# Hybrid attention step on eight cores: prompts' values summed, copied and stored in place, norm scaling priced off GpSimd, stores on semaphores of their own

## The chip, the cores and the metric

One Trainium2 chip, 8 cores, one program with different data on each. Each core works on two of the 16 prompts (512 tokens) and on one half of one of the four latent sequences (1024 own tokens); the other half's 1024 tokens are read for keys and values only. The metric is the device time of the slowest core in microseconds. Engines: TensorE (PE), VectorE (DVE), ScalarE (ACT), GpSimd (POOL, which also issues the casting loads) and SyncE (SP, which issues plain loads, stores and transposing DMAs).

## What is computed

The reference, cut to the part that matters here:

```python
h = modulate(y_p, norm1_w, sh1, sc1)             # RMS norm, scale, shift
z = h @ w_in                                     # q, k, v, u, g side by side
q = rms_norm(q, q_norm_w); k = rms_norm(k, k_norm_w)   # per 64-wide map
new_k.append(k); new_v.append(v)                 # prompts only: outputs state_k, state_v
att = diff_attention(q, k, v, lam, subln_w, lam_init)  # two softmax maps a head
sgu = spatial_gating(u, g, sgu_norm_w, w_s, b_s)
y = y + g1 * (concat([att, sgu]) @ w_o)
y = y + g2 * sq_relu_mlp(modulate(y, norm2_w, sh2, sc2), w_ff1, w_ff2)
```

Latent tokens go through the same steps with rotary keys and queries, and attend to all latent keys of their sequence and to 256 cached ones. The prompts' keys (after their norm) and values are outputs of their own, `sk` and `sv` on the core.

## The kernel before

The program is written by a planner, `Sched`. Python generators ("threads") post instructions with an estimated cost to a queue per engine; the planner runs a clock of its own, takes from each engine's queue by priority (a low number goes first), and writes the instructions out in that order. On the chip each engine then works strictly in that order and waits on semaphores only. So a wait that the planner did not foresee holds up everything behind it on that engine, and a change of a cost or of a planned event changes the order of later work. Constants such as `STORE_SLACK` (6 us) delay an event in the planner's clock, not on the chip. `pick` chooses the engine that would finish first by estimated queue and cost.

Tokens stand in tiles of 128: tiles 0 to 3 are prompts, 4 to 11 own latent tokens, 12 to 19 the other half. Heads are worked on in four pairs p, each with 256 columns of q, k and v.

The first projection, `proj0`, runs over 24 units (p, kind, t0), each with two token tiles and 256 columns: q and k of pair 0, v of pairs 0 and 1, for the twelve own tiles. Because the modulation comes in four blocks of input rows, it goes over all units four times (`b` = 0 to 3, eight matmuls a unit each time) and keeps partial sums in f32 tiles `acc1` (`ac_0v...` in the trace). From block 1 on the order is `VU` (value units) and then `KU` (key and query units). `kept_bank` adds each bank into its sum; at `b == 3`, for values, it forms the final sum. For latent tiles it goes straight to `VV` (bf16, used by attention). For prompts it goes to a staging tile `vf` of pool `outs[p]` (one tile each: `t2` for pair 0, `t3` for the others; `t` in the trace), is copied to `VV`, and stored to `sv`; the tile comes back when the store has landed. Keys and queries go on to `chain_qk` (norm, weights, rotation in `rope_in`, which uses `t1` and `t2`, then a transposing DMA to `KT` or `QT`). A prompt's key unit also forms its output in a tile `kf` of `outs[p]` and stores it to `sk`.

All stores of `sk` and `sv` carry the key "sk": one semaphore, and each waits, at its issue on SP, for the one before. Event `drained[key]` says that an `acc1` tile is free. The first four value sums lie where two input buffers `xt` go, the next eight (`VU[4:12]`) under `hO`, the normed and modulated other-half tiles: `half_free` lets group 12 (tiles 12 and 13) go when `VU[4:8]` are drained and group 14 when `VU[8:12]` are.

Other-half tiles come through `norm_x`: load, square sum on ScalarE, `scale` (L535) on the engine that `pick` names, then `late_group` transposes two tiles on TensorE (L465) and modulates them into `hO` on VectorE or ScalarE. `proj0` then does k and v of pair 0 on these groups, `late_v1` v of pair 1. The buffers for these loads are three, so tile 17's load waits for the scale of tile 14, and so on.

After that, `attention(0)` starts when `proj0` has ended, all `KU` units are drained and the transposes are in. It has priority over the projections of later pairs, which fill TensorE between its steps. L455 is the helper for matmuls, L465 for transposes, L488 for ScalarE, L510, L517 and L562 for VectorE.

Of the kernel before, what the change touches and what calls it, by code (L numbers as in the profile page):

```python
# [12 lines left out]
ALU = mybir.AluOpType  # L13
# [20 lines left out]
STORE_SLACK = 6000.0  # L34
# [82 lines left out]
class Sched:  # L117
# [416 lines left out]

    def scale(self, out, a, s):  # L535
        n = count(a)
        e = self.pick({"act": self.cact(n, 1), "dve": self.cdve((out, a), n, scal=1), "pool": 150 + 0.9 * n})
        if e == "act":
            return self.act(out, a, AF.Copy, scale=s)
        if e == "dve":  # L540
            return self.ts(out, a, s, None, ALU.mult)
        return self.post("pool", 150 + 0.9 * n, lambda: self.add(
            "pool", lambda e: e.tensor_scalar(out=out, in0=a, scalar1=s, scalar2=None, op0=ALU.mult), reads=[a, s], writes=[out]), LAT["pool"])  # L543

    def stt(self, out, a, s, b, op0, op1, accum=None):
# [61 lines left out]
def count(ap):  # L607
    return int(np.prod([n for _, n in ap.ap[1:]]))
# [14 lines left out]
def build_program():  # L623
# [34 lines left out]
    S = Sched(nc)  # L658
# [4 lines left out]
    def bank(j):  # L663
        return PS[:, j * 512:(j + 1) * 512]
# [56 lines left out]
    t2s = Pool(S, [S.sbuf("t2", [128, 512], F32, z1 + 6144)])  # L721
    t3s = Pool(S, [S.sbuf("t3", [128, 512], F32, SB + 12 * K)])
# [26 lines left out]
    slices = [S.sbuf("wsl%d" % i, [128, 4, 256], BF16, b0 + 24 * K + i * 2048) for i in range(2)]  # L749
    slcs = Pool(S, range(2))  # L750
    OWN = range(0, 12, 2)
    VU = [(1, "v", t) for t in (4, 6, 8, 10, 0, 2)] + [(0, "v", t) for t in OWN]
    KU = [(0, "k", t) for t in (4, 6, 8, 10, 0, 2)] + [(0, "q", t) for t in (4, 6, 0, 2, 8, 10)]
    where = {u: SB + (78 * K + i * 2048 if i < 4 else 62 * K + (i - 4) * 2048) for i, u in enumerate(VU)}
    for i, u in enumerate(KU):
# [4 lines left out]
    drained = {k: Ev() for k in where}  # L760
# [17 lines left out]
    sc_ev, ident_ev, const_ev, tab_ev, lam_ev = Ev(), Ev(), Ev(), Ev(), Ev()  # L778
# [203 lines left out]
    QTev = [evs(6) for _ in range(4)]  # L982
    VVev = [evs(11) for _ in range(4)]
    proj_end, att_end, sc_end, av_done = evs(4), evs(5), evs(5), evs(5)
    outs = [t2s] + [t3s] * 3
    chains = {p: [] for p in range(4)}
    for e in (att_end, sc_end, av_done):
        e[4].fire()
# [1 line left out]
    def chain_qk(b, kind, t0, p, op):  # L990

        s = p % 2
        g8 = lambda a: a.rearrange("p (g d) -> p g d", d=64)
        yield op
        key = (p, kind, t0)
        kept = b is None
        z = acc1[key] if kept else bank(b)
        sq = yield sqs
        st = yield stats
        early = kept or p > 0 and t0 >= 4  # L1000
        if kept:
            yield S.act(sq, z, AF.Square)
        elif p > 0 and t0 < 4:
            z = yield t1s
            yield [S.act(sq, bank(b), AF.Square), S.copy(z, bank(b))]
            banks.give(b)
        elif early:
            kj = yield krs
            zn = kr[kj]
            yield [S.act(sq, z, AF.Square), S.copy(zn, z)]  # L1010
            banks.give(b)
        else:
            yield S.act(sq, z, AF.Square)
        yield S.red(st, g8(sq))
        yield rsqrt(st, st, 1.0 / 64)
        rb = bview(st, ((1, 8), (0, 64)))
        if t0 < 4:
            if kept:
                sqs.give(sq)
                yield S.tt(g8(z), g8(z), rb, ALU.mult)  # L1020
                sq = z
            else:
                yield S.tt(g8(sq), g8(z), rb, ALU.mult)
            if kept:
                pass
            elif p > 0:
                t1s.give(z)
            else:
                banks.give(b)
            stats.give(st)  # L1030
            kj = yield krs
            zn = kr[kj]
            wi = 0 if kind == "q" else 2
            ops = [S.tt(g8(zn), g8(sq), bview(qkw_t[:, wi, :], ((0, 8), (1, 64))), ALU.mult)]
            if kind == "k":
                kf = yield outs[p]
                for hf in range(2):
                    ops.append(S.tt(bview(kf[:, hf * 16:hf * 16 + 1], ((64, 8), (32, 2), (1, 16))),
                                    bview(sq[:, hf * 32:hf * 32 + 1], ((64, 8), (16, 2), (1, 16))),
                                    bview(qkw_t[:, wi, hf * 32:hf * 32 + 1], ((0, 8), (16, 2), (1, 16))), ALU.mult))  # L1040
            yield ops
            if kept:
                drained[key].fire()
            else:
                sqs.give(sq)
            if kind == "k":
                S.store(sk[t0 * 128:(t0 + 2) * 128, p * 256:(p + 1) * 256].rearrange("(t p) n -> p t n", p=128),
                        kf.rearrange("p (t n) -> p t n", t=2), "sk").then(lambda: S.at(STORE_SLACK if p else 0.0, lambda: outs[p].give(kf)))
        else:
            sqs.give(sq)  # L1050
            if kept:
                kj = yield krs
                out = kr[kj]
                yield S.spawn(rope_in(z, kind, t0 - 4, rb, out, drained[key]), 18.4 + 0.1 * KU.index(key))
                zn = out
            else:
                if not early:
                    kj = yield krs
                    zn = kr[kj]
                    yield S.tt(g8(zn), g8(z), rb, ALU.mult)  # L1060
                    banks.give(b)
                yield S.spawn(rope(zn, kind, t0 - 4, rb if early else None), 23 if p else RP + (1 if kind == 'q' else 0))
            stats.give(st)
        dst = QT[s] if kind == "q" else KT[s]
        yield sc_end[p - 2 if p >= 2 else 4]
        if p == 1:
            yield slot1_ev
        if p == 0:
            yield group_ev[18] if kind == "q" or t0 >= 12 else xnev[18]
        yield S.turn(dst[:, t0:t0 + 2].rearrange("p t h n -> p (t h) n"), zn, "kr%d" % kj)  # L1070
        krs.give(kj)
        if p == 0:
            yield TURN_SLACK
        (QTev if kind == "q" else KTev)[p][t0 // 2].fire()
# [41 lines left out]
    def chain_v(b, t0, p, op):  # L1116
        s = p % 2
        yield [op, av_done[p - 2 if p >= 2 else 4]]
        dst = VV[s][:, t0:t0 + 2, :, 0:128]
        v4 = lambda a: a.rearrange("p (t h d) -> p t h d", t=2, h=2)  # L1120
        sv_rows = sv[t0 * 128:(t0 + 2) * 128, p * 256:(p + 1) * 256].rearrange("(t p) n -> p t n", p=128) if t0 < 4 else None
        if t0 < 4:
            vf = yield outs[p]
            yield S.copy(vf, bank(b))
            banks.give(b)
            yield S.copy(dst, v4(vf))
        else:
            yield S.copy(dst, v4(bank(b)))
            banks.give(b)
        VVev[p][t0 // 2].fire()  # L1130
        if t0 < 4:
            S.store(sv_rows, vf.rearrange("p (t n) -> p t n", t=2), "sk").then(lambda: S.at(STORE_SLACK if p else 0.0, lambda: outs[p].give(vf)))

    def cached(p):
        s = p % 2
# [33 lines left out]
    def kept_bank(p, kind, t0, b, j, op):  # L1169
        key = (p, kind, t0)  # L1170
        a = acc1[key]
        yield op
        if b == 0:
            yield S.copy(a, bank(j))
            banks.give(j)
        elif b < 3:
            yield S.tt(a, a, bank(j), ALU.add)
            banks.give(j)
        elif kind != "v":
            e = S.tt(a, a, bank(j), ALU.add)  # L1180
            e.then(lambda: banks.give(j))
            chains[p].append(S.spawn(chain_qk(None, kind, t0, p, e), 18.5 + 0.1 * KU.index(key)))
        else:
            dst = VV[p][:, t0:t0 + 2, :, 0:128]
            v4 = lambda x: x.rearrange("p (t h d) -> p t h d", t=2, h=2)
            if t0 < 4:
                vf = yield outs[p]
                yield S.tt(vf, a, bank(j), ALU.add)
                banks.give(j)
                drained[key].fire()  # L1190
                yield S.copy(dst, v4(vf))
                S.store(sv[t0 * 128:(t0 + 2) * 128, p * 256:(p + 1) * 256].rearrange("(t p) n -> p t n", p=128),
                        vf.rearrange("p (t n) -> p t n", t=2), "sk").then(lambda: outs[p].give(vf))
            else:
                yield S.tt(dst, v4(a), v4(bank(j)), ALU.add)
                banks.give(j)
                drained[key].fire()
            VVev[p][t0 // 2].fire()
# [26 lines left out]
        op.then(proj_end[0].fire)  # L1225

    def late_v1():
        yield [drained[k] for k in VU[:6]]
        for t0 in range(12, 20, 2):
            yield group_ev[t0]  # L1230
            op = yield from proj_bank(wring[2], "v", t0, 1)
        op.then(v_done.fire)
# [692 lines left out]
```

## Time and profile before

| what | us |
|---|---|
| median of three runs | 2457.11 |
| lowest | 2454.3 |
| the profiled execution's own time | 2455.81 |
| its span (slowest core) | 2454.5 |
| spans of all cores | 2442.1 to 2454.5 |
| TensorE busy | 2353.1 |
| VectorE busy | 1124.4 |
| ScalarE busy | 730.3 |
| GpSimd busy | 248.1 |

The highest of the three runs, 2809.05 us, was a disturbed one. A row by stretch gives the busy time of each engine in it; what is missing to the stretch's length is idle time. Times are from the start of the span. TensorE's busy share is over 90% from the fourth of the forty slices of the page on, so the idle time lies early.

### The profile page before, as it was taken

To read this page: it belongs to the slowest core of one execution; us is meant where nothing else is said; L and a number is where in the kernel's file an instruction comes from. 1 tells how busy PE (TensorE), PEld (TensorE's weight loads), DVE (VectorE), ACT (ScalarE), POOL (GpSimd) and SP (SyncE) were. 2 spreads that over 40 slices of the span, in tenths; PEclk is the share of its full clock that TensorE was granted. 3 is DMA by queue.
4 is the path that set the end of the run, shared out by engine and by line. 5 is a ranking of instruction groups with operands and counts; after the bars stand their busy time and mean duration, and the time that the engine had idled before them with its cause. 6 is when DMAs were issued, how large, how long until landed. Compare 5 with 4: busy or idle time off the path is not lost.

```text
span 2454.5 us, 38393 instructions; the slowest of 8 cores (2442.1 to 2454.5 us)
## 1 busy us (share of the span) xinstructions
PE 2353.1 (96%) x16074; PEld 1355.6 (55%) x16224; DVE 1124.4 (46%) x2211; ACT 730.3 (30%) x1195; POOL 248.1 (10%) x400
## 2 busy tenths in 40 slices
PE   3688999999999999999999999999999999999999
PEld 2566878788788854444444444444444444444444
DVE  2466887636633163553101332322524626528347
ACT  2516477767756561222231001001010010010110
POOL 1113521211210030000100000000000000000000
PEclk7789999999999999999999999999999999999999
DMA  9995676867664285976562222222433423323346
GB/s 214 198 146 168 110 95 101 109 104 111 98 108 88 49 138 131 246 202 135 82 109 52 52 52 52 52 52 56 90 61 65 90 52 77 78 51 79 66 94 187
DMA packets 168728, 251.56 MB, mean 102 GB/s; under 512 B 101104, under 2 KB 106864, under 8 KB 154480
## 3 DMA queue, kind: packets, MB, share of 16 engines
q0 software_dynamic: 54816, 169.14, 39.4%
q1 hardware_dynamic: 113744, 79.97, 13.8%
q8 instruction: 131, 2.15, 0.4%
q14 instruction: 37, 0.30, 0.1%
HBM read 348.28 MB, written 32.67 MB: 155 GB/s over the span
## 4 chain that ended last, share of the span: by engine, by line
PE 92%; DMA 3%; DVE 3%; ACT 1%; issue 1%; POOL 1%; SPq 0%; DVEq 0%; POOLq 0%
PE ps L455 91%; DMA ada<-wa 1%; PE ps L465 1%; DMA xt<-xp 1%; DMA KT<-kr 1%; DMA sv<-t 1%; DVE t L510 1%; POOL xn L543 0%; DMA tab<-rsin 0%; DVE hT L517 0%; DVE xn L517 0%; DVE kr L510 0%; DVE st L562 0%; DVE hT L558 0%; ACT xn L488 0%
## 5 line engine op out<-in xcount | busy, mean ns | idle before, releaser
L455 PE MATMUL ps<-hT,wf 128*128 128x512 bf16 x3010 | 661.8, 379 | 3.3
L455 PE MATMUL ps<-wf,aT 128*128 128x512 bf16 x3009 | 661.2, 379 | 3.5 <-issue 0.3
L455 PEld LDWEIGHTS ps<-hT,wf 128*128 128x128 bf16 x3072 | 300.4, 98 | 362.2 <-issue 0.8
L455 PEld LDWEIGHTS ps<-wf,aT 128*128 128x128 bf16 x3072 | 300.1, 98 | 362.5 <-issue 0.8
L488 ACT ACTIVATE tm<-ps 128x512 f32<-128x512 f32 x192 | 114.4, 597 | 1029.5 <-PE ps L455 1029.5
L510 DVE TENSOR_TENSOR aT<-tm 128x512 bf16<-128x512 f32 x192 | 132.7, 692 | 543.8 <-ACT tm L488 543.8
L455 PE MATMUL ps<-wr,hT 128*128 128x256 bf16 x2880 | 352.0, 278 | 23.5 <-DVE hT L517 22.7
L488 ACT ACTIVATE P<-ps 128x1024 bf16<-128x1024 f32 x304 | 296.3, 1020 | 132.0 <-PE ps L455 131.5
L455 PEld LDWEIGHTS ps<-wr,hT 128*128 128x128 bf16 x2880 | 279.0, 100 | 68.9 <-issue 34.3
L510 DVE TENSOR_TENSOR acc<-acc,ps 128x512 f32<-128x512 f32 x216 | 148.4, 687 | 154.6 <-PE ps L455 153.1
L455 PE MATMUL ps<-VV,P 128*128 128x129 bf16 x2432 | 164.4, 220 | 1.1 <-DVE S L510 0.7
L510 DVE TENSOR_TENSOR tm<-ps,g_t 128x512 f32<-128x512 f32 x168 | 115.9, 690 | 95.0 <-PE ps L455 94.8
L455 PEld LDWEIGHTS ps<-VV,P 128*128 128x128 bf16 x2432 | 140.2, 97 | 29.0 <-issue 28.4
L586 POOL DMA_DIRECT2D wf<-wf x64 | 34.0, 531 | 1183.7 <-PE ps L455 1148.4
L455 PE MATMUL ps<-wr,hO 128*128 128x256 bf16 x1024 | 123.5, 277 | 0.0
L455 PEld LDWEIGHTS ps<-wr,hO 128*128 128x128 bf16 x1024 | 99.7, 100 | 14.5 <-issue 2.3
L455 PE MATMUL ps<-QT,KT 64*128 64x256 bf16 x1216 | 92.8, 272 | 1.7 <-ACT P L488 1.7
L455 PE MATMUL ps<-hT,wu 128*128 128x512 bf16 x374 | 84.6, 379 | 0.5
L455 PE MATMUL ps<-wo,sguT 128*128 128x512 bf16 x375 | 84.2, 379 | 0.5
L510 DVE TENSOR_TENSOR acc<-acc,tm 128x512 f32<-128x512 f32 x120 | 82.9, 691 | 3.7
L586 POOL DMA_DIRECT2D wr<-wa x96 | 51.3, 552 | 276.5 <-PE ps L455 276.5
L465 PE MATMUL ps<-identb,xn 128*128 128x128 bf16 x320 | 31.8, 273 | 44.7 <-DVE xn L517 30.2
(178 smaller groups left out, 1628.0 us busy)
## 6 DMA issues: line engine op xcount, KB each, us to landing
wf<-wf POOLq DMA_DIRECT2D x64, 1024.0 KB, 8.6
wr<-wa POOLq DMA_DIRECT2D x96, 256.0 KB, 6.7
ada<-wa POOLq DMA_DIRECT2D x32, 512.0 KB, 17.1
xt<-xs POOLq DMA_DIRECT2D x16, 1024.0 KB, 8.8
x1d<-xw SPq DMA_DIRECT2D x12, 1024.0 KB, 6.9
x1b<-x1d SPq DMA_DIRECT2D x48, 256.0 KB, 3.6
wr<-wqkv POOLq DMA_DIRECT2D x44, 256.0 KB, 9.6
wo<-wo POOLq DMA_DIRECT2D x32, 256.0 KB, 10.5
```

The source lines that it names most:

```text
L455: ins = e.matmul(o, lhsT=l, rhs=r, start=st, stop=sp, skip_group_check=True)
L465: ins = e.transpose(o, i, ident)
L488: "act", lambda e: e.activation(out=out, in_=in_, func=func, bias=bias, scale=scale, **kw),
L510: return self.post(eng, cost, lambda: self.add(eng, lambda e: e.tensor_tensor(out=out, in0=a, in1=b, op=op), reads=[a, b], writes=[out]), ...
L586: eng, lambda e: e.dma_start(out=out, in_=src), writes=[out], key=key, dr=dr), 0, nbytes=nb, prio=prio)
```

## The change

- `scale` prices GpSimd at 150 + 2.6 ns an element instead of 150 + 0.9, both where it chooses and where it plans.
- At `b == 3` a prompt's values are summed in place in their `acc1` tile, copied to `VV` and stored from there; the tile counts as drained when the store has landed.
- `VU` is reordered: latent units of both pairs first, the four prompt units last. With it the places of the sums change (`where` goes by position) and `late_v1` names its units by pair.
- Pair 0's prompt keys use `t3` (which shares its bytes with the rotation table `tab`, hence a wait for `tab_ev`) instead of `t2`, and give it back `STORE_SLACK` after the store, as the other pairs did.
- Stores of `sk` and `sv` have keys by unit ("skk0", "skv0", ...) instead of one.

```diff
-        e = self.pick({..., "pool": 150 + 0.9 * n})
+        e = self.pick({..., "pool": 150 + 2.6 * n})
...
-    VU = [(1, "v", t) for t in (4, 6, 8, 10, 0, 2)] + [(0, "v", t) for t in OWN]
+    VU = [(p, "v", t) for p in (1, 0) for t in (4, 6, 8, 10)] + [(p, "v", t) for p in (1, 0) for t in (0, 2)]
...
-    outs = [t2s] + [t3s] * 3
+    outs = [t3s] * 4
...
             if kind == "k":
+                yield tab_ev
                 kf = yield outs[p]
...
-                        ..., "sk").then(lambda: S.at(STORE_SLACK if p else 0.0, lambda: outs[p].give(kf)))
+                        ..., "skk%d" % (t0 // 2)).then(lambda: S.at(STORE_SLACK, lambda: outs[p].give(kf)))
...
-            S.store(sv_rows, vf..., "sk").then(lambda: S.at(STORE_SLACK if p else 0.0, lambda: outs[p].give(vf)))
+            S.store(sv_rows, vf..., "skv%d" % (t0 // 2)).then(lambda: S.at(STORE_SLACK, lambda: outs[p].give(vf)))
...
             if t0 < 4:
-                vf = yield outs[p]
-                yield S.tt(vf, a, bank(j), ALU.add)
+                yield S.tt(a, a, bank(j), ALU.add)
                 banks.give(j)
-                drained[key].fire()
-                yield S.copy(dst, v4(vf))
+                yield S.copy(dst, v4(a))
                 S.store(sv[...],
-                        vf..., "sk").then(lambda: outs[p].give(vf))
+                        a..., "skv%d" % (t0 // 2 + 2 * p)).then(drained[key].fire)
...
     def late_v1():
-        yield [drained[k] for k in VU[:6]]
+        yield [drained[k] for k in VU if k[0] == 1]
```

## Rows read from the trace of the kernel before

**Rows 1.** The page's head, and TensorE in its list of busy times.
```profile
span 2454.5 us, 38393 instructions; the slowest of 8 cores (2442.1 to 2454.5 us)
...
PE 2353.1 (96%) x16074; PEld 1355.6 (55%) x16224; DVE 1124.4 (46%) x2211; ACT 730.3 (30%) x1195; POOL 248.1 (10%) x400
```

**Rows 2.** Time by stretch: stretch, length, busy (instructions) by engine; granted clock, DMA.
```profile
0.00:188.00 188.00, 116.40 (x959) 89.54 (x959) 82.34 (x140) 57.06 (x91) 32.80 (x65) 0.80 0.98 187
...
191.00:280.00 89.00, 78.38 (x705) 68.06 (x706) 68.68 (x117) 52.01 (x108) 44.89 (x32) 0.91 0.50 124
205.00:265.00 60.00, 49.39 (x454) 42.68 (x453) 45.37 (x80) 37.23 (x79) 32.05 (x17) 0.89 0.38 110
265.00:306.00 41.00, 41.00 (x378) 36.74 (x376) 38.04 (x66) 17.69 (x51) 22.01 (x25) 1.00 0.92 143
306.00:437.00 131.00, 130.54 (x1621) 104.92 (x1619) 99.48 (x263) 96.83 (x159) 22.41 (x39) 1.00 0.65 99
437.00:446.00 9.00, 5.54 (x79) 4.16 (x78) 7.21 (x23) 7.59 (x13) 5.98 (x9) 1.00 1.46 124
```

**Rows 3.** Waits of TensorE, 180 to 330 us: total, times, longest.
```profile
PE ps L465 <- POOL xn L543: 7.1, 2, 4.1
PE ps L465 <- ACT st L498: 3.5, 1, 3.5
```

**Rows 4.** Timeline of TensorE, 185 to 330 us: start, length, work, [idle before, releaser].
```profile
191.01 17.35 PE L455 MATMUL ps<-wr,hT 128*128 128x256 bf16 x144 [2.71 <-DVE hT L517]
...
213.59 2.95 PE L465 MATMUL ps<-identb,xn 128*128 128x128 bf16 x32 [3.48 <-ACT st L498]
...
226.74 1.95 PE L465 MATMUL ps<-identb,xn 128*128 128x128 bf16 x32
...
237.99 1.49 PE L465 MATMUL ps<-identb,xn 128*128 128x128 bf16 x16 [4.06 <-POOL xn L543]
...
252.96 1.01 PE L465 MATMUL ps<-identb,xn 128*128 128x128 bf16 x8 [3.07 <-POOL xn L543]
...
261.62 18.50 PE L455 MATMUL ps<-wr,hO 128*128 128x256 bf16 x168
...
306.26 0.61 PE L455 MATMUL ps<-QT,KT 64*128 64x256 bf16 x8
```

**Rows 5.** Waits of VectorE, 180 to 330 us: total, times, longest.
```profile
DVE hO L517 <- ACT hO L488: 5.9, 7, 1.7
DVE t L510 <- DMA sv<-t: 4.8, 2, 2.6
```

**Rows 6.** The tile `sv`, 180 to 300 us (four stores).
```profile
DMA to landing us min/median/max: 2.1/3.0/10.0
```

**Rows 7.** The tile `xn`: instructions, duration ns min/median/max, first and last start.
```profile
L517 DVE TENSOR_SCALAR xn<-xt,st x16: 1276/1278/1287, 11.9 to 241.2; 128x2048 bf16<-128x2048 f32 x16
L543 POOL TENSOR_SCALAR xn<-xt,st x3: 5432/5438/5981, 213.6 to 246.8; 128x2048 bf16<-128x2048 f32 x3
...
L488 ACT ACTIVATE xn<-xt,st x1: 2002/2002/2002, 196.6 to 196.6; 128x2048 bf16<-128x2048 f32 x1
```

**Rows 8.** VectorE's groups, 205 to 265 us: count, busy us, mean ns, idle before.
```profile
L510 DVE TENSOR_TENSOR t<-ac_0k,sink 128x256 f32<-128x256 f32 x8 | 9.2, 1207 | 0.0
...
L510 DVE TENSOR_TENSOR kr<-ac_0k,st 128x512 bf16<-128x512 f32 x4 | 2.6, 682 | 0.0
L510 DVE TENSOR_TENSOR ac_0k<-ac_0k,st 128x512 f32<-128x512 f32 x2 | 2.3, 1130 | 0.0
...
L510 DVE TENSOR_TENSOR t<-ac_0q,sinq 128x256 f32<-128x256 f32 x1 | 0.4, 417 | 0.0
```

**Rows 9.** SP's queue, 185 to 330 us: start, length, DMA issues.
```profile
263.61 0.58 SPq L591 DMA_DIRECT2D sk<-t  x1
...
268.92 0.38 SPq L591 DMA_DIRECT2D sk<-t  x1
...
270.71 16.32 SPq L597 DMA_TRANSPOSE QT<-kr  x6
```

## What I expect of it, before it ran

> **What bounds the kernel now.** I read the page's busy times first. TensorE is busy 2353.1 of 2454.5 us [rows 1], so at most 101.4 us can be won by better ordering, and the question is where they lie. The table of time by stretch answers it: 71.6 us of the idle time fall before 188 us, 10.6 us between 191 and 280 us, under 0.5 us between 306 and 437 us and 3.5 us between 437 and 446 us [rows 2]. Nothing of the change acts before the last block of the first projection, which starts at 191 us: `scale` is called by `norm_x` for tiles 12 to 19 alone, prompts' values are finished only at `b == 3`, and the new order of `VU` moves equal units about in blocks 1 and 2. So the stretch from 191 us to the end of pair 0's attention near 440 us is what the change can move. 2% of this kernel is 49 us, about what a measurement can tell from no change; the 10.6 us and their aftermath lie far inside it.
>
> The waits of TensorE in that stretch come next: 7.1 us in two waits for GpSimd's `xn`, and 3.5 us in one put down to ScalarE's `st` [rows 3]. The timeline shows the places: before 213.59, 237.99 and 252.96 us, each time ahead of the transposes (L465) of a group of other-half tiles [rows 4]. The clock suffers behind them: the mean granted clock from 191 to 280 us is 0.91, where 1.0 stands for 2.4 GHz and 0.5 for 1.2 GHz; from 265 us on it is 1.00 [rows 2].
>
> **How much TensorE could win.** From 191 to 280 us it runs 24 units of 8 matmuls, 384 matmuls on `hO` and 128 transposes. Undisturbed, a matmul takes 18.50/168 = 0.110 us and a transpose 1.95/32 = 0.061 us [rows 4]. 576 x 0.110 + 128 x 0.061 = 71.2 us, against 89.0 us taken: 17.8 us over. The first 144 matmuls start at the low clock after the 2.71 us wait for `hT`, which the change does not touch; they took 17.35 instead of 15.9 us, so 1.5 us stay. The ceiling is **16.3 us**: 10.6 of waits and 5.7 of low clock behind them.
>
> **The change part by part.**
>
> *Values in place.* Before, all of pair 1's and pair 0's prompt values go through single tiles, `t3` and `t2`. VectorE, which works in order, stands 4.8 us until the store has let a tile go [rows 5]; one store took 10.0 us to land, the median is 3.0 [rows 6]. Behind VectorE stand the adds that free the banks. So I read the 3.5 us before 213.59 us as this stall arriving at TensorE one step later, though the view names ScalarE. The new sum costs the same instruction on `a`, the copy into `VV` is the same, and four store issues stay four: nothing added, 4.8 us of VectorE and the 3.5 us removed. The new wait is elsewhere: group 14's `hO` overwrites the four value tiles, so its modulation waits for their stores. The values are the first 12 units; at 8 x 0.110 = 0.88 us a unit and 1.5 us of slow start they are done at 203 us, their stores issued by 204, and at 10.0 us each is down by 214. The undisturbed order reaches group 14 only after the last unit (214 us), group 12's transposes (2 us) and its 96 matmuls (10.6 us), at 226 us. Cover: 12 us, cost nothing; without that cover it would cost what is left of the landing.
>
> *No scaling on GpSimd.* The three took 5.43 to 5.98 us each, where the same operation takes 1.28 us on VectorE and 2.00 us on ScalarE [rows 7]; the planner had priced them at 150 + 0.9 x 2048 = 1993 ns. With 2.6 it reads 5475 ns, and an engine free within 3.5 us wins. Both GpSimd waits, 7.1 us, go. The loads of later tiles, which wait for the scale of an earlier one, leave earlier too. Price: 3 x 1.28 = 3.8 us more on VectorE (or 6.0 on ScalarE). Return: beside GpSimd's scales VectorE's `t<-ac_0k,sink` took 1.207 us where its like on `ac_0q` took 0.417 [rows 8]: 8 x 0.79 = 6.3 us returned.
>
> The Trainium skill, "GPSIMD Engine Reference", Engine selection, speaks against this part: it calls one-input work on GpSimd roughly line-rate. An estimate from that page would be 2048/1.2 = 1.7 us, and by it the 7.1 us and their low clock would not come back and the time would be near 2450 us. The row's 5.44 us decide, so it gets no chance of its own. [...]
>
> *K through `t3` with slack.* Pair 0's two prompt key units now share one tile that the planner gives back 6 us after the store has landed. Before, their stores were issued 5.3 us apart, the later at 268.92 us, the first Q transposes from 270.71 us [rows 9]. The second key unit moves back by up to 3.0 + 6 = 9 us, still before pair 0's last Q transpose, and its wait for `tab` is over before 191 us. Cost nothing, unless Q ends first. In exchange `t2` is free for rotations throughout. Separate semaphores remove waits on SP; what they would bring beyond the stalls above I put at nothing.
>
> **What gives part of it back.** TensorE's lead is kept only if pair 0's attention starts earlier too: it starts at 306.26 us [rows 4], runs on a chain of scores, exponentials and one score buffer, and TensorE fills its gaps with later projections. At its end that filler is already short: TensorE idles 3.5 of the 9 us from 437 us [rows 2]. A lead that attention doesn't share comes back as idle time there. Attention waits for the key and query chains, which are VectorE's: it is busy 45.4 of 60 us from 205 and 38.0 of 41 us to 306 [rows 2], 83.4 of 101 in all. The change alters this work by +3.8 - 6.3 - 0.9 (two `ac_0k` products, 1.130 against 0.682 us [rows 8]) = -3.4: 80.0 us. At its present filling, 83%, that ends 4 us earlier; at the 93% of the later stretch, 15 us earlier. With 4.8 us of the 17.6 idle us gone and the rest kept, 80.0 + 12.8 = 92.8, 8 us earlier; if the 5.9 us of mutual waits with ScalarE on `hO` [rows 5] shrink by half, 11 us earlier. I take **11 us**, since ScalarE, which made VectorE wait there, was itself late through the stall. Ends for the range: 4 and 16.3.
>
> **The sum.** Ceiling 16.3, of which attention's start lets 11 through. The profiled execution took 2455.8 us (span 2454.5 and 1.3 around it), 1.3 under the median of 2457.1. 2455.8 - 11 = **2445 us**. Of all cores the slowest counts; before, core 2 was that, with the rows shown.
>
> **Rivals.**
> *All of it (0.20).* VectorE fills its gaps to 93%, attention starts 15 us earlier: 2455.8 - 16 = 2439 to 2441 us. For it: the moved work is plainly priced now. Against it: some waits between ScalarE and VectorE are their own.
> *VectorE eats it (0.18).* Attention starts at most 4 us earlier because the extra scales and the earlier modulation push the chains back, or the scales stay on GpSimd because both other queues are over 3.5 us deep, so the edit doesn't do what it says: 2452 to 2456 us. For it: the 93% after 265 us. Against it: 7.2 us returned against 3.8 taken.
> *Slower (0.08).* The key tile. If the store of the first prompt key lands late (10.0 us as the worst value store) the second key unit follows 10.0 + 6 + about 1 = 17 us after the first. It decides once this lies behind the last Q transpose: attention then starts up to 17 - 5.3 = 12 us later than planned before, and with TensorE ahead the filler is gone: up to 2455.8 + 10 = 2466 us.
>
> **How the numbers follow.** Forecast 0.50, own range 2441 to 2449; rivals as given; 0.04 for orders that fall out otherwise. 2437 to 2458 takes in all but most of the slower case and the 0.04. Within 2%: 0.96; slower by over 2%: 0.03 (a planner's order that starves TensorE in attention); faster by over 2%: 0.01, since 49 us are not idle behind 191 us.
>
> **What would show it.** No `xn` on GpSimd and no VectorE wait for `sv`; no TensorE wait above 1 us between 200 and 265 us; granted clock 1.0 from 200 us on; the end of the late projections near 264 instead of 280 us; pair 0's first scores near 295; idle time at attention's end grown by some 5 us. Wrong would be: a TensorE wait before group 14's or 16's transposes for stores or loads, first scores not before 303, or a late second key transpose.

## The result, and the profile after

The changed kernel takes 2441.64 us (median of 4 runs, 2439.97 to 2445.57) against 2457.11 before. Two of four runs of the kernel before, 2809.05 and 2838.46 us, were disturbed and are left out; the other two, 2454.3 and 2457.11 us, against these four give the ratio 0.9945, 95% interval 0.9921 to 0.9969. The profiled execution took 2442.56 us with a span of 2441.5 us. The forecast of 2445 us was 3.4 us too high, but the step that it rests on failed: VectorE's key and query chains are not what pair 0's attention last waited for. Three smaller steps, on the loads, the key tile and attention's end, failed with it.

The page's head and its busy times (its slowest core is now core 7, before it was core 2):

```profile
span 2441.5 us, 38536 instructions; the slowest of 8 cores (2432.1 to 2441.5 us)
...
PE 2355.1 (96%) x16224; PEld 1350.7 (55%) x16224; DVE 1115.9 (46%) x2209; ACT 732.6 (30%) x1204; POOL 224.6 (9%) x393
```

TensorE's busy time is about what it was (2355.1 against 2353.1 us, with 150 more matmuls on record than in [rows 1]); the span is shorter by idle time and low clock. Time by stretch, core 7 (stretch, its length, busy us and instructions of PE, PEld, DVE, ACT, POOL; granted clock, DMA share, GB/s):

```profile
185.34:205.00 19.66, 19.66 (x168) 17.06 (x169) 15.41 (x24) 11.68 (x18) 0.53 (x1) 0.93 0.46 148
205.00:265.00 60.00, 55.27 (x563) 48.92 (x562) 51.81 (x97) 41.25 (x96) 26.47 (x28) 1.00 0.60 135
185.34:280.00 94.66, 89.88 (x864) 79.14 (x864) 81.44 (x147) 58.44 (x128) 35.86 (x41) 0.99 0.60 135
282.50:306.00 23.50, 23.44 (x268) 18.57 (x268) 18.61 (x51) 18.29 (x32) 0.00 (x0) 0.93 0.63 122
...
437.00:446.00 9.00, 9.00 (x111) 7.29 (x110) 5.53 (x19) 6.25 (x12) 2.12 (x4) 1.00 1.10 182
```

Against [rows 2]: from 205 to 265 us, which now lies 5.7 us later in the program, VectorE is busy 51.81 us instead of 45.37 and TensorE 55.27 instead of 49.39, at clock 1.00 instead of 0.89. The idle time near 440 us, 3.46 of 9 us before, is zero, and from 400 to 460 us TensorE is busy 59.99 of 60 us, so it has not merely moved ahead.

TensorE's waits, 180 to 330 us (total, times, longest), and the places of them in its timeline (start, length, work, idle before and releaser):

```profile
PE ps L465 <- DVE xn L517: 3.6, 2, 2.4
PE ps L455 <- DVE hT L517: 2.7, 1, 2.7
PE ps L455 <- DVE t L558: 2.6, 1, 2.6
```

```profile
185.34 17.23 PE L455 MATMUL ps<-wr,hT 128*128 128x256 bf16 x144 [2.71 <-DVE hT L517]
...
216.93 1.95 PE L465 MATMUL ps<-identb,xn 128*128 128x128 bf16 x32 [2.38 <-DVE xn L517]
...
228.22 1.05 PE L465 MATMUL ps<-identb,xn 128*128 128x128 bf16 x16 [1.25 <-DVE xn L517]
...
262.25 17.70 PE L455 MATMUL ps<-wr,hT 128*128 128x256 bf16 x160
282.56 0.61 PE L455 MATMUL ps<-QT,KT 64*128 64x256 bf16 x8 [2.61 <-DVE t L558]
```

The two waits for GpSimd and the one for `st` [rows 3] are gone. In their place stand 3.6 us for VectorE's `xn`, and 2.6 us just ahead of pair 0's first scores, which start at 282.56 us instead of 306.26 [rows 4].

Two marks serve for the rest: the start of the last block (the first line of that fence, 191.01 us in [rows 4]) and the end of the span. From one to the other the cores took 2258.1 to 2263.6 us before, median 2261.4, and 2248.8 to 2256.2 us after, median 2250.8: **10.6 us won where the change acts**. Most of it is TensorE's idle time (medians of cores): 10.5 us before and 5.4 after from the first mark to pair 0's first scores, 3.5 and 0 from there to 330 us after the mark (on the slowest core after, 2.9). The first scores came 113.5 us (median of the cores) after the first mark, now 95.5. On the slowest cores, which make the metric, the end comes 7.3 us earlier (2263.5 and 2256.2 us after the mark); the other 5.7 of the 13.0 us between the spans lie ahead of the last block. That block starts at 184 to 191 us on the cores of the kernel before, at 183 to 189 us after, and at 182 to 188 us in the tenth experiment below, where the code ahead of it is left as before, so nothing shows that these 5.7 us are the change's. In several runs some cores, those of the kernel before too, lost up to 30 us at mean granted clocks under 0.98 (core 1 of the first experiment at 0.980), so the figures by core below are from cores at 0.98 or more.

### The profile page after: what moved, and what is told of

Same layout as the page of the kernel before. It is cut to its first block, busy times and chain, and to the rows that moved or that the text cites. A ratio compares the mean times of both kernels' runs of the same rounds, so it can differ in the third digit from the quotient of the medians.

```text
span 2441.5 us, 38536 instructions; the slowest of 8 cores (2432.1 to 2441.5 us)
## 1 busy us (share of the span) xinstructions
PE 2355.1 (96%) x16224; PEld 1350.7 (55%) x16224; DVE 1115.9 (46%) x2209; ACT 732.6 (30%) x1204; POOL 224.6 (9%) x393
## 4 chain that ended last, share of the span: by engine, by line
PE 92%; DMA 3%; DVE 2%; ACT 1%; POOL 0%; issue 0%; SPq 0%; DVEq 0%; ACTq 0%
PE ps L455 92%; DMA ada<-wa 1%; DMA xt<-xp 1%; PE ps L465 1%; DMA wr<-wa 1%; DMA xt<-xs 1%; DVE xn L517 1%; ACT xn L488 0%; DVE hT L517 0%; DVE t L510 0%; DMA tab<-rsin 0%; DMA QT<-kr 0%; DVE kr L510 0%; POOL ac_0q L510 0%; ACT hT L488 0%
## 5 line engine op out<-in xcount | busy, mean ns | idle before, releaser
L488 ACT ACTIVATE tm<-ps 128x512 f32<-128x512 f32 x192 | 114.2, 597 | 1029.4 <-PE ps L455 1029.4
L488 ACT ACTIVATE P<-ps 128x1024 bf16<-128x1024 f32 x304 | 296.8, 1020 | 134.5 <-PE ps L455 134.2
L455 PEld LDWEIGHTS ps<-QT,KT 64*128 64x128 bf16 x1216 | 47.0, 94 | 36.3 <-issue 32.0
## 6 DMA issues: line engine op xcount, KB each, us to landing
wo<-wo POOLq DMA_DIRECT2D x32, 256.0 KB, 10.4
```

The source lines that it names most:

```text
L455: ins = e.matmul(o, lhsT=l, rhs=r, start=st, stop=sp, skip_group_check=True)
L488: "act", lambda e: e.activation(out=out, in_=in_, func=func, bias=bias, scale=scale, **kw),
```

## The experiments

Twelve kernels were run. Each is given by its ratio to the kernel before on the same chip, with its interval, and by the two marks on its profiled cores. "End" is the time from the last block's start to the end, "first scores" their distance from the same mark; both are medians of cores; the "hold" is explained at 9 to 12. The marks of the kernel before are those of its one profile above.

| kernel | first scores | end | ratio (95%) |
|---|---|---|---|
| before | 113.5 | 2261.4 | 1 |
| changed, again | 95.2 | 2250.1 | 0.9912 (0.9877 to 0.9948) |
| 1 before + price 2.6 | 112.9 | 2265.1 | 1.0025 (0.9995 to 1.0055) |
| 2 changed, price 0.9 | 112.4 | 2269.3 | 1.0021 (0.9995 to 1.0047) |
| 4 before + own semaphores | 113.1 | 2261.8 | 0.9958 (0.9922 to 0.9993) |
| 5 changed, keys on `t2` | 112.6 | 2264.1 | 0.9974 (0.9937 to 1.0012) |
| 6 changed, old order | 108.7 | 2259.9 | 0.9950 (0.9910 to 0.9989) |
| 7 changed, norms first | 97.9 | 2250.3 | 0.9900 (0.9862 to 0.9938) |
| 8 changed, eviction on ScalarE | 94.2 | 2247.8 | 0.9872 (0.9825 to 0.9920) |
| 9 first + hold | 110.4 | 2260.9 | 0.9965 (0.9939 to 0.9991) |
| 10 before + hold | 112.1 | 2264.0 | 0.9980 (0.9957 to 1.0003) |
| 11 sixth + hold | 101.2 | 2253.7 | 0.9876 (0.9852 to 0.9901) |
| 12 seventh, eighth and hold | 97.4 | 2247.7 | 0.9858 (0.9837 to 0.9878) |

The ratio goes by the slowest core and so takes in the cores at low clock. Where the change was run again, 22 of the 26 runs of the kernel before that count have a core under 0.98, and 3 of the 7 of the changed kernel. So its ratio there says 22 us, where the marks say 11 and the median spans of the cores at 0.98 or more are 12.4 us apart (2448.3 and 2435.9). Whether the change has a part in how often such cores appear is not shown. The experiments are read by the marks.

**1. The price alone, 2. all but the price, 3. the change again.** The first two part the change in two.

The first makes this edit, and the like in the `post` below it, in the kernel before; the second makes the reverse edit in the changed kernel.

```diff
-        e = self.pick({"act": self.cact(n, 1), "dve": self.cdve((out, a), n, scal=1), "pool": 150 + 0.9 * n})
+        e = self.pick({"act": self.cact(n, 1), "dve": self.cdve((out, a), n, scal=1), "pool": 150 + 2.6 * n})
```

> The kernel before with the price of GpSimd scaling alone changed (2.6 instead of 0.9 ns an element). Theory A (GpSimd's slow scales were the larger part): both TensorE waits for GpSimd's xn (7.1 us) and some 3 us of low clock behind them go, the wait of 3.5 us put down to ScalarE's st stays: 6 to 9 us faster, ratio 0.996 to 0.998. Rival B (the loads of the other-half tiles are the limit whatever engine scales): TensorE waits as long for VectorE's xn instead: within 3 us of before. The attention of pair 0 starts 6 to 10 us earlier by A, no earlier by B.

> The changed kernel with the old price of 0.9 ns an element, so everything but the price. Theory A: the 3.5 us wait goes, GpSimd's scales and their 7 us of waits stay, 3 to 6 us faster than before, ratio about 0.998. Rival B (the stall on the store was the main thing, since it also delayed the loads): most of the change's gain is here, 8 us or more faster, ratio 0.9965 or less, and the waits for GpSimd's xn shrink below 3 us.

> The changed kernel again, on the same chip as its parts. By the traces, from the first matmul of the last block to the end each core took 7.4 to 9.5 us less (four cores compared); the rest of the 13.5 us between the medians lies before the change acts. Theory A: so it is 8 to 11 us faster than before here, ratio 0.9955 to 0.9967. Rival: the change also speeds up the first 190 us, then 13 us or more, ratio 0.9945 or less, and the last block starts earlier on the mean of the cores in every run.

By the marks neither half gains, and both together gain 11 us, in the third as in the first run of the change; the third's ratio of 0.9912 is what its rival gave, its marks what theory A gave. In the first, theory A had the waits for GpSimd right and the time wrong: the scalings are gone from GpSimd, but VectorE, now earlier, runs into stores. Its waits on core 6, 195 to 290 us:

```profile
DVE t L510 <- DMA sk<-t: 5.3, 1, 5.3
DVE t L510 <- DMA sv<-t: 4.2, 1, 4.2
```

The first line is new: the wait for the store of pair 0's first prompt key, on the tile `t2` that the second key needs. All eight cores show it, with 1.6 to 8.5 us, and none of the kernel before does. TensorE's lead is then lost in pair 0's attention (core 6, 180 to 460 us):

```profile
PE ps L455 <- ACT P L488: 8.9, 6, 3.0
```

Five of these six waits, about 6 us, fall between 411 and 425 us, at attention's end. That is the giving back that the prediction described: TensorE ahead, attention not. In the second kernel, all but the price, waits for GpSimd stay (core 1, 180 to 330 us); its planner put five scalings there, where the kernel before has three, so it differs from the changed kernel by more than those three:

```profile
PE ps L465 <- POOL xn L543: 4.5, 1, 4.5
PE ps L465 <- DVE xn L517: 3.7, 1, 3.7
PE ps L465 <- DVE ac_0k L510: 2.9, 1, 2.9
```

**4. Own semaphores alone.** Only the names of the stores' semaphores change, in the kernel before (here the keys'; the two stores of values likewise).

```diff
-                        kf.rearrange("p (t n) -> p t n", t=2), "sk").then(lambda: S.at(STORE_SLACK if p else 0.0, lambda: outs[p].give(kf)))
+                        kf.rearrange("p (t n) -> p t n", t=2), "skk%d" % (t0 // 2)).then(lambda: S.at(STORE_SLACK if p else 0.0, lambda: outs[p].give(kf)))
```

> The kernel before with only the keys of its stores changed, a semaphore for each kind and pair of tiles; staging tiles, order and price as before. Theory A: VectorE still waits for the store to let the staging tile go, so nothing: within 2 us of before. Rival: SP's waits for earlier stores (11.4 us in the stretch) were what made the stall long: the two VectorE waits fall from 4.8 to under 2 us and the kernel is 3 us or more faster.

The end moved by 0.4 us. The ratio's interval just excludes 1, but by the marks nothing is won behind the last block's start, as the prediction had it.

**5. The keys back on `t2`, 6. the old order of the values.** Each takes one part out of the changed kernel.

The fifth:

```diff
-    outs = [t3s] * 4
+    outs = [t2s] + [t3s] * 3
...
-                        kf.rearrange("p (t n) -> p t n", t=2), "skk%d" % (t0 // 2)).then(lambda: S.at(STORE_SLACK, lambda: outs[p].give(kf)))
+                        kf.rearrange("p (t n) -> p t n", t=2), "skk%d" % (t0 // 2)).then(lambda: S.at(STORE_SLACK if p else 0.0, lambda: outs[p].give(kf)))
```

The sixth:

```diff
-    VU = [(p, "v", t) for p in (1, 0) for t in (4, 6, 8, 10)] + [(p, "v", t) for p in (1, 0) for t in (0, 2)]
+    VU = [(1, "v", t) for t in (4, 6, 8, 10, 0, 2)] + [(0, "v", t) for t in OWN]
```

> The changed kernel with pair 0's prompt keys back on t2 (given back when the store has landed, as before). What the two runs of the parts showed: the gain needs an earlier start of pair 0's attention, and only the whole change had it (95 to 97 us behind the first matmul of the last block, against 109 to 115 for before and for either part). Theory A: t2 free for the rotations is what moves the attention's start; so here it falls back to 103 us or later and half of the gain or more is lost (core median 2441 us or more). Rival B: the values in place do it, by keeping VectorE running; then the start stays at 95 to 97 and the core median at 2436 us.

> The changed kernel with the old order of the value units (prompts' units fifth and sixth, seventh and eighth). Group 12 of the other half now waits for the value stores, not group 14. Theory A: the stores land 3 us after their issue when no staging tile holds them up, about 9 us behind the block's first matmuls, so group 12 is not late by more than 1 to 2 us and the order is worth 0 to 3 us: core median 2436 to 2439 us. Rival B: the order is what made the change work, because in the planner's clock group 12 goes only when the stores have landed: a TensorE wait of 3 us or more before the first transposes returns and the core median is 2442 us or more.

Taking the key tile out loses the whole gain (2264.1 against 2250.8), taking the order out 9 us of it. In the fifth VectorE's wait for `sk` is back (core 3, 180 to 300 us):

```profile
DVE t L510 <- DMA sk<-t: 2.5, 2, 2.1
```

It is 2.5 to 4.3 us on seven cores and 9.6 on one, so the stall alone is not the 13 us. In the sixth rival B had the time right and its cause wrong: the wait was expected at the first transposes, it isn't there, and no core's VectorE waits for a store. What differs is what TensorE does ahead of the first scores. Its timeline in the sixth, core 2 (last block from 184.03 us):

```profile
260.12 21.12 PE L455 MATMUL ps<-wr,hT 128*128 128x256 bf16 x192
281.08 8.46 PE L455 MATMUL ps<-wr,hO 128*128 128x256 bf16 x76
292.01 0.61 PE L455 MATMUL ps<-QT,KT 64*128 64x256 bf16 x8 [2.46 <-DVE kr L558]
```

and in the fifth, core 3:

```profile
294.47 1.04 PE L455 MATMUL ps<-QT,KT 64*128 64x256 bf16 x8 [5.57 <-DVE kr L558]
```

Instead of the changed kernel's 160 matmuls on `hT` there are 192 and then 76 on `hO`, units of pair 1. The releaser `DVE kr L558` is the copy that empties the PSUM bank of one of them; in the changed kernel it is `DVE t L558`, on all eight cores and with 2.2 to 2.6 us. In none of the kernels run is a key or a query shown as the releaser of the first scores; where one is shown it is such a copy. On many cores none is shown: in the kernel before (but for 1.5 us for ScalarE's `kr` on core 7), the second, the seventh and the twelfth TensorE comes to the first scores straight from units of pair 1. So it did on core 2 of the kernel before, between the projections of the other half and the first scores of [rows 4]:

```profile
279.96 21.12 PE L455 MATMUL ps<-wr,hT 128*128 128x256 bf16 x192
300.93 5.40 PE L455 MATMUL ps<-wr,hO 128*128 128x256 bf16 x48
```

There ScalarE's timeline ends its last copy out of a bank 0.2 us ahead of the first scores at 306.26, after standing for another transpose:

```profile
305.47 0.60 ACT L488 ACTIVATE kr<-ps 128x512 bf16<-128x512 f32 x1 [2.66 <-DMA KT<-kr]
```

Both kernels also give time back at attention's end, where the changed kernel has no idle time: from 215 to 330 us after the first mark TensorE idles 4.9 us in the sixth and 6.1 in the fifth (medians of cores; 3.5 in the kernel before). Core 2 of the sixth (columns as in [rows 2]):

```profile
420.00:430.00 10.00, 5.25 (x80) 3.98 (x82) 5.74 (x28) 8.23 (x13) 2.63 (x4) 0.95 1.13 153
```

**7. The norms first, 8. the eviction on ScalarE.** Two attempts at the waits that the changed kernel is left with: the norms of the other-half tiles are placed ahead of the values' chains, and the copy that empties the bank of a prompt's key or query unit in pairs 1 to 3 goes to ScalarE.

```diff
-        S.spawn(norm_x(tt), NX)
+        S.spawn(norm_x(tt), 12.5 if tt >= 12 else NX)
```

```diff
-            yield [S.act(sq, bank(b), AF.Square), S.copy(z, bank(b))]
+            yield [S.act(sq, bank(b), AF.Square), S.copy(z, bank(b), "act")]
```

> The changed kernel with the norms of tiles 12 to 19 at a planner's priority ahead of the last block's adds (12.5 instead of 18). Theory A: the scale of tile 13 stood behind adds and value copies and held back three loads by some 12 us; with it ahead the loads go out within 12 us of the block's first matmuls instead of 20, the two TensorE waits for VectorE's xn (2.4 to 3.6 us) go, and 2 to 4 us are won: core median 2432 to 2434 us. Rival B: the adds, now behind, hold the banks: TensorE waits move to VectorE's adds, and it is the same within 2 us or slower.

> The changed kernel with the copy that frees a prompt key's bank in pairs 1 to 3 always on ScalarE. Theory A: the 2.3 us TensorE waits for VectorE's t at the attention's start, and the low clock behind it, are that copy behind VectorE's queue; on ScalarE it goes: 2 to 4 us won, core median 2432 to 2434 us. Rival B: the copy is only the last of a full VectorE queue; another eviction or the keys' transpose ends last instead, and the time stays within 1 us.

The seventh does what it says: on core 3 the loads leave at 197.67 us, 14.3 after the last block's start (changed kernel: 20.3), and no wait for `xn` over 0.4 us is left on any core. The end gains 0.5 us only, though, as neither theory had it: the first scores came 2.4 us later, and behind them TensorE idles 3.9 us in attention, 2.1 of it in one wait for ScalarE's `P`. The eighth gained 3.0 us at the end and 1.3 in the first scores; what is left ahead of them, 0.5 to 1.8 us, is again a copy out of a bank, now ScalarE's `t`.

**9 to 12. Who gets the banks.** Pair 0's attention asks for six fixed PSUM banks (the tiles `ps` in which TensorE leaves its results here, until VectorE or ScalarE has copied them out). Where pair 1's units for the other half's keys (tiles 12 on) have taken some of them by then, it waits until these are emptied. The hypothesis was that this order, which comes out of the planner's costs, makes the difference between the kernels. One condition holds it, called the hold here: the first of these units waits for an event that fires in attention(0) just ahead of its request (`yield (banks, range(6))`).

```diff
+                if (p, k, t0) == (1, "k", 12):
+                    yield asked0
...
+    asked0 = Ev()
...
+            asked0.fire()
```

> The kernel before with the scaling's GpSimd price at 2.6 (as in the first experiment) and one line more: the projection of pair 1 places its unit for key columns 12 to 15 only once attention(0) has asked for its six PSUM banks. Theory A (attention(0) starts late because units of pair 1 hold banks that it asks for, and their evictions come late on a full VectorE; the keys and queries of pair 0 are not what sets the start): the first scores come about 95 to 101 us after the last block's start, against 109 to 113 with the price alone; TensorE's waits of 6 to 9 us for ScalarE's P at attention(0)'s end shrink; from the last block's start to the end 2250 to 2255 us, against 2264 with the price alone and 2261 before; mean span of undisturbed cores 2436 to 2440, against 2448. Rival B (the chains on VectorE that make pair 0's keys and queries, or the tile for the keys, set the start): the first scores stay at 107 to 113 and the end at 2261 to 2265, with TensorE waiting longer just ahead of the first scores.

> The kernel before with the same one line (pair 1's unit for key columns 12 to 15 waits until attention(0) has asked for its banks) and nothing else. Theory A: the waits for GpSimd's scaling (7 to 10 us of TensorE's idle time behind the last block's start) stay, as nothing moves them; the first scores come earlier by up to 10 us, at 100 to 106 after the last block's start, but what TensorE does ahead of them is only put behind them, so that the end moves by 0 to 4 us: 2257 to 2261. Rival B: the first scores stay at 110 or later, the end at 2261 to 2263.

> The changed kernel with the old order of the values' chains (as in the sixth experiment) and the same one line. Theory A: the loss of that experiment (2260 from the last block's start to the end against 2250 of the changed kernel; first scores at 106 to 112 against 95) was bank order and comes back: first scores at 94 to 100, end 2250 to 2254. Rival B (the old order itself costs, through VectorE): end 2257 to 2261, first scores at 105 or later.

> The changed kernel with three things together: the last block's norms drawn ahead of the values' chains (seventh experiment), the prompt keys' evictions on ScalarE (eighth), and the one line that fixes the bank order. Theory A: the gains add, as they lie in different stretches: first scores at 92 to 97 after the last block's start, from there to the end 2244 to 2247 us (2250 for the changed kernel, 2248 for the eighth), mean span of undisturbed cores 2429 to 2431. Rival B (attention's own work takes back what its start gains): the end at 2247 to 2250, the span within 1 us of the eighth's 2432.

The eleventh came as the hypothesis has it, its end inside the expected range, its first scores 1 us late: the hold gives back 6 of the 9 us that the old order had lost, and the 76 matmuls of pair 1 ahead of the first scores are 20 (core 3, last block from 184.03 us):

```profile
259.20 21.12 PE L455 MATMUL ps<-wr,hT 128*128 128x256 bf16 x192
280.16 2.35 PE L455 MATMUL ps<-wr,hO 128*128 128x256 bf16 x20
284.77 0.61 PE L455 MATMUL ps<-QT,KT 64*128 64x256 bf16 x8 [2.26 <-ACT kr L488]
```

The ninth did not: 4 us against the first, not 10 and more. So the banks are not all. What it has and the eleventh hasn't are VectorE's waits for stores (core 3, 199 to 279 us; and the longer one in its timeline):

```profile
DVE t L510 <- DMA sk<-t: 8.9, 1, 8.9
DVE t L510 <- DMA sv<-t: 4.9, 2, 3.0
```

```profile
251.84 0.75 DVE L510 TENSOR_TENSOR t<-ac_0q,sinq 128x256 f32<-128x256 f32 x2
261.47 0.76 DVE L510 TENSOR_TENSOR t<-ac_0k,qkw_t 128x256 f32<-128x256 f32 x2 [8.88 <-DMA sk<-t]
```

Behind this instruction, in VectorE's order, stand copies that empty banks. TensorE waits 6.2 us for one of ScalarE's (`kr` of L488) ahead of the first scores; that the stall is what made it late is argued from that order, not shown link by link. I read it so: with GpSimd off the path, the staging tiles are the next limit; the change removes them too, the price alone doesn't. Which of the two tiles counts for how much within the ninth was not tried, and neither was the hold alone on the changed kernel.

The tenth gained nothing, its first scores at 112.1 as its rival had them: with GpSimd's waits in place TensorE has no lead to keep. The twelfth is the fastest kernel of the study (2436.63 us, median of 4 runs), by its marks level with the eighth: the norms and the hold add nothing to it, as its second theory had it, and TensorE idles 3.4 us behind the first scores as in the seventh.

## Where the prediction was wrong, and where it was right

The step that failed is "Attention waits for the key and query chains, which are VectorE's", from which its 11 us were worked out. The runs show something else ahead of the first scores: units of pair 1 in TensorE's order, and a copy that empties a PSUM bank of one of them. The parts follow in the prediction's order.

**The ceiling, 16.3 us.** Right as a ceiling; it was not reached. Of the 10.6 us of waits, 6.2 came back in other places (3.6 for `xn`, 2.6 for a bank). Of the 5.7 us of low clock most was won: 0.99 from 185 to 280 us, where it had been 0.91. After the new wait for the bank it is 0.93 from 282.5 to 306 us: 23.5 x 0.07 = 1.6 us lost again.

**Values in place.** Right: no wait of VectorE for `sv` is left, and group 14's cover held. So was the reading of the 3.5 us put down to `st`: all cores of the five kernels with staged values profiled (before, 1, 4, 9, 10) show that wait, 1.9 to 5.0 us, and no core of the others does. The four stores, with their landing times:

```profile
L591 SPq DMA_DIRECT2D sv<-ac_1v x2: 410/630/850, 196.4 to 197.0; - x2
L591 SPq DMA_DIRECT2D sv<-ac_0v x2: 467/484/500, 197.9 to 198.4; - x2
...
DMA to landing us min/median/max: 2.6/3.3/3.6
```

By 203 us all are down; the prediction had counted with 214, by the worst case of [rows 6].

**Scaling off GpSimd.** Right on the waits, and in part on VectorE's return. The tile `xn`, and VectorE's products from 205 to 265 us:

```profile
L517 DVE TENSOR_SCALAR xn<-xt,st x19: 1274/1279/1289, 11.2 to 234.8; 128x2048 bf16<-128x2048 f32 x19
```

```profile
L510 DVE TENSOR_TENSOR kr<-ac_0q,qkw_t 128x512 bf16<-128x512 f32 x2 | 4.7, 2408 | 0.0
L510 DVE TENSOR_TENSOR t<-ac_0k,sink 128x256 f32<-128x256 f32 x8 | 3.8, 531 | 0.0
...
L510 DVE TENSOR_TENSOR ac_0k<-ac_0k,st 128x512 f32<-128x512 f32 x2 | 2.4, 1244 | 0.9 <-ACT st L498 0.9
```

Three scalings came to VectorE, none to GpSimd. The `sink` products fell from 1207 ns [rows 8] to 531: 8 x 0.68 = 5.4 us returned where 6.3 were put; the two `ac_0k` products, put at 0.9 us less, did not get faster. And 3.5 us went back: the two `kr<-ac_0q,qkw_t` products, 1.27 us before (from 272.48 us), now fall beside GpSimd's work on `ac_0q` and take 4.7. How GpSimd slows VectorE is seen in two of its scalings before, and in four of VectorE's products beside the second:

```profile
213.59 5.44 POOL L543 TENSOR_SCALAR xn<-xt,st 128x2048 bf16<-128x2048 f32 x1 [11.63 <-ACT st L498]
...
232.42 5.43 POOL L543 TENSOR_SCALAR xn<-xt,st 128x2048 bf16<-128x2048 f32 x1 [5.84 <-ACT st L498]
```

```profile
233.08 4.32 DVE L510 TENSOR_TENSOR t<-ac_0k,sink 128x256 f32<-128x256 f32 x4
```

All four products began and ended within the one scaling, at about 1.1 us each where their undisturbed like takes 0.41, and that scaling took no longer than the first, beside which VectorE had no such products. So VectorE was slowed but not shut out for the whole of GpSimd's instruction, and GpSimd lost nothing; cores 0, 3 and 5 show the same.

Wrong was that the loads of later tiles "leave earlier too". GpSimd's queue after, and then the same loads before:

```profile
205.65 1.57 POOL L586 DMA_DIRECT2D xt<-xs  x3 [13.77 <-DVE xn L517]
...
217.08 0.61 POOL L586 DMA_DIRECT2D xt<-xs  x1 [3.37 <-DVE xn L517]
```

```profile
198.91 0.53 POOL L586 DMA_DIRECT2D xt<-xs  x1 [1.22 <-ACT xn L488]
201.43 0.53 POOL L586 DMA_DIRECT2D xt<-xs  x1 [1.99 <-DVE xn L517]
```

They left 20.3 us after the last block's start instead of 7.9 and 10.4. Of the three behind them two left earlier than before, by 7 and 2 us, and the last 6 us later. The scale that frees the tile of the first two stands on VectorE and ScalarE, behind the values' adds and copies. That is where the 3.6 us for `xn` come from, and with the norms first (seventh) both are gone. So "no TensorE wait above 1 us between 200 and 265 us" failed by this step.

**K through `t3`, put at nothing.** As a cost that was right: SP issues the second prompt key 13.4 us after the first instead of 5.3 [rows 9], with the last query transposes behind it, and the rival "Slower" did not come.

```profile
247.31 0.57 SPq L591 DMA_DIRECT2D sk<-t  x1
258.07 2.61 SPq L597 DMA_TRANSPOSE QT<-kr  x2
260.72 0.58 SPq L591 DMA_DIRECT2D sk<-t  x1
262.64 8.37 SPq L597 DMA_TRANSPOSE QT<-kr  x4
```

As a worth it was the largest error of the sum's parts. The step looked for a stall in the trace of before, found none for `sk`, and stopped there. The stall appears once VectorE is early: 1.6 to 8.5 us in the first experiment, 6.1 to 8.9 in the ninth. Without the new tile the whole gain is lost (fifth), though the stall there is 2.5 to 4.3 us on most cores; how the rest comes about, through the order that the planner then writes or otherwise, is not shown.

**What sets attention's start.** This step failed. It took VectorE's chains of pair 0's keys and queries for the limit and derived first scores 11 us earlier. They came 18 us earlier by the marks. On the two slowest cores 12 of the 18 us are TensorE's own lead: it came to pair 1's units 76.9 us after the last block's start (262.25 us) instead of 89.0 (279.96 us). The other 6 are pair 1's units themselves, fewer of which now stand ahead of the first scores (160 matmuls instead of 240). The queries are issued to the last by 262.64 + 8.37 = 271.0 us and land 5.3 us later at the median (the view of the DMAs, 240 to 320 us), at about 276; the first scores start at 282.56 us, 0.15 us behind a copy out of a bank on VectorE:

```profile
281.72 0.69 DVE L558 COPY t<-ps 128x512 f32<-128x512 f32 x1
```

The chains still count for when attention(0) may ask for its banks, since its request stands behind the drained key and query units; but what its first scores are shown to wait for last, where a wait is shown, is PSUM, and the order in which it and pair 1's units ask for it. The sixth and eleventh kernels, the hold apart, show that order to be worth 6 us; that it alone makes the gain is refuted by the ninth and tenth.

**The giving back.** The sign "idle time at attention's end grown by some 5 us" was wrong for the changed kernel: 3.46 us became 0, because attention gained more lead (18 us) than TensorE (12 us). The mechanism itself is real: the first, the fifth and the sixth experiment show it, with 7.9, 6.1 and 4.9 us at attention's end where the kernel before has 3.5.

**The sum.** 11 us were forecast and 10.6 measured behind the last block's start on the median of the cores, 7.3 on the slowest. That agreement is partly luck: the ceiling was missed by the 6.2 us of new waits and attention took back nothing, two errors of opposite sign. The 3.4 us by which the median lies below 2445 are no more than the start of the last block varies by, and on the slowest core that start gave 5.7 us which the prediction had not counted on. The sentence that 2% is about what a measurement can tell was too coarse: the interval is a quarter of a per cent either way, and 0.55% is a difference.

The Trainium skill calls one-input work on GpSimd roughly line-rate ("GPSIMD Engine Reference", Engine selection); the measurement decides against it here, with 5.43 to 5.98 us for a scaling that took 1.28 us on VectorE [rows 7], and with the price that keeps these scalings off GpSimd its waits are gone from every core (first experiment).

## What to carry to other kernels

A stall that a trace doesn't show may only be hidden behind another: when a change removes the first limit, price every shared tile behind it as if its user came earlier by the whole gain. Ask of a stage's start which resource its first instruction takes last (here a PSUM bank), not only which data; the releaser ahead of that instruction, where one is shown, names it. And where several edits are tied together, take each out of the whole as well as adding each alone: here the two parts tried alone on the kernel before, the price and the semaphores, read as nothing by the marks, and each of three parts taken out cost 9 to 18 us. An edit to a planned program changes the order of later work as well as its own stall, and such a figure is the worth of both.

## What was not expected of the hardware

Cores of one run with the same program differed in granted clock and time by more than the change is worth, without a die as the border. Two cores of the first experiment (span, mean granted clock):

```profile
core 4: 2476.3 us, clock 0.970
...
core 6: 2445.9 us, clock 0.991
```

The loss lies early: from 250 to 350 us core 4 has a granted clock of 0.81 and core 6 of 0.98, from 500 to 1000 us 0.99 and 1.00. What lowers the clock on such a core isn't settled. And a store of the same 256 KB landed after 2.2 us and after 11.3 us within this study (`sk`, the kernel before and the ninth).
